# A four-layer decoder trunk on eight cores: a bank, some squares and one item's keys, values and h in other places

## The edit

The fifth z group goes to bank 1 and the sixth to bank 0. In the second attention layer the squares of output chunks 6 and 7 stand behind the next item's second pair of exps, and the sum of the final norm one unit later. Keys and values of item 1 are made behind the z groups of item 0 and no longer inside item 0; half of h of item 1 is made by VectorE; the squares of item 1 stand between the copies of q. Two output groups of item 14 stand ahead of the last item's units. In the last stretch ScalarE does the eight scalings of item 14 behind its last Ln and Exp. In the pooling tiles the four parts of one job of VectorE are placed after groups 0, 1, 1, 2 and not 1, 1, 2, 2.

```diff
+PRE = (("rb", LAST - 1, 0), ("rb", LAST - 1, 1))
+FILL = {0: (("rb", LAST - 1, 2), ("rb", LAST - 1, 3)), 1: (("rb", LAST - 1, 4),), 2: (("rb", LAST - 1, 5),),
+        3: (("rb", LAST - 1, 6),), 4: (("rb", LAST - 1, 7),), 5: (), 6: (("rb", LAST, 0, 0), ("rb", LAST, 0, 1)),
+        7: (("st", "F", LAST - 1), ("rb", LAST, 0, 2), ("rb", LAST, 0, 3))}
...
-Z_BANK = (0, 6, 2, 3, 0, 1, 6, 7)
+Z_BANK = (0, 6, 2, 3, 1, 0, 6, 7)
...
     if i < 0:
-        return {7: range(8)}
+        return {5: (0, 1, 2), 6: (3, 4, 5), 7: (6, 7)}
     if i + 1 < 8:
         return {2: (0, 1), 3: (2,), 4: (3, 4, 5), 5: (6,), 7: (7,)}
-    return {2: (0,), 3: (1,), 4: (2,), 5: (3,), 6: (4, 5), 7: (6, 7)}
+    return {3: (0, 1), 4: (2,), 5: (3, 4), 6: (5,), 7: (6, 7)}
...
@@ the order of TensorE
-                    if u == 1 and i - 1 >= 8:
+                    if u == 2 and i - 1 >= 8:
                         norm_sum(("st", "F", i - 1), ("F", i - 1))
-                    if 0 <= i + 1 < 8:
+                    if 0 <= i + 1 < 8 and i:
                         if u == K_AT:
                             k_group(i + 1, TB)
...
-                    if c == (0 if attn else 3) and i + 2 < NI:
+                    if c == 0 and i + 2 < NI:
                         norm_sum(("st", i + 2), ("B", i + 2))
                     if c == 1 and attn:
                         turn(i, 7)
+                if i < 0:
+                    k_group(1, TB)
+                    v_group(1, TB)
...
+            for key in PRE:
+                out_b(key[1], key[2])
             for u in range(8):
                 if u < 7:
                     scores(LAST, u + 1, 0)
@@ ScalarE
+                    if u == 0 and i - 1 >= 8:
+                        for c in range(6, 8):
+                            act.wait_ge(s_rb, RB[(i - 1, c)])
+                            squares_b(("F", i - 1), c, xq[(i - 1) % 2])
-                    if u == 1 and i - 1 >= 8:
+                    if u == 2 and i - 1 >= 8:
...
-                for c in range(8):
+                for c in range(0, 8, 2 if i < 0 else 1):
                     if i + 2 < NI:
                         shifted(("B", i + 2), "h", c, h, layer_of(i + 2), TB)
...
                 if 8 <= i < LAST - 1:
-                    for c in range(4, 8):
+                    for c in range(4, 6):
                         act.wait_ge(s_rb, RB[(i, c)])
                         squares_b(("F", i), c, xq[i % 2])
...
-                    if hf == 1:
-                        x = xq[(LAST - 1) % 2][:, c, :]
-                        act.wait_ge(s_yp, c + 1)
-                        act.activation(out=x, in_=x, func=AF.Copy,
-                                       scale=vecs_sb[:, V_FG + c:V_FG + c + 1]).then_inc(s_yg, 1)
...
+            for c in range(8):
+                x = xq[(LAST - 1) % 2][:, c, :]
+                act.wait_ge(s_yp, c + 1)
+                act.activation(out=x, in_=x, func=AF.Copy, scale=vecs_sb[:, V_FG + c:V_FG + c + 1]).then_inc(s_yg, 1)
@@ VectorE
-                    if gi in (1, 2) and (l, t, 0) in VJOBS:
-                        ad_job(VJOBS[(l, t, 0)], 2 * gi - 2)
-                        ad_job(VJOBS[(l, t, 0)], 2 * gi - 1)
+                    if (l, t, 0) in VJOBS:
+                        for k in ((0,), (1, 2), (3,), ())[gi]:
+                            ad_job(VJOBS[(l, t, 0)], k)
...
-                    if u == 0 and i - 1 >= 8:
+                    if u == 1 and i - 1 >= 8:
                         add_squares(("F", i - 1), 1, xsq2, TB)
...
+                if i < 0:
+                    dve.wait_ge(s_mm, MM[("zb", 0, 7)])
+                    dve.wait_ge(s_tmp, TMP[(("B", 1), 7)])
+                    dve.wait_ge(s_ad, AD[("ad", 2, 5)])
+                    for c in range(1, 8, 2):
+                        dve.tensor_scalar(out=h[:, c, :], in0=xn[:, c, :], scalar1=gs[:, 16 + c:17 + c],
+                                          scalar2=mods[:, shift_col(2) + c:shift_col(2) + c + 1],
+                                          op0=ALU.mult, op1=ALU.add).then_inc(s_hd, 1)
+                    kv_out(1, TB)
+                    v_out(1, TB)
...
+            for key in PRE:
+                residual_b(key[1], key[2])
```

More of the change, by code:

```diff
@@ L36 @@
 LAST = NI - 1
-FILL = {0: (("rb", LAST - 1, 0), ("rb", LAST - 1, 1)), 1: (("rb", LAST - 1, 2), ("rb", LAST - 1, 3)),
-        2: (("rb", LAST - 1, 4),), 3: (("rb", LAST - 1, 5),), 4: (("rb", LAST - 1, 6),), 5: (("rb", LAST - 1, 7),),
-        6: (("rb", LAST, 0, 0), ("rb", LAST, 0, 1)), 7: (("st", "F", LAST - 1), ("rb", LAST, 0, 2), ("rb", LAST, 0, 3))}
+PRE = (("rb", LAST - 1, 0), ("rb", LAST - 1, 1))
+FILL = {0: (("rb", LAST - 1, 2), ("rb", LAST - 1, 3)), 1: (("rb", LAST - 1, 4),), 2: (("rb", LAST - 1, 5),),
+        3: (("rb", LAST - 1, 6),), 4: (("rb", LAST - 1, 7),), 5: (), 6: (("rb", LAST, 0, 0), ("rb", LAST, 0, 1)),
+        7: (("st", "F", LAST - 1), ("rb", LAST, 0, 2), ("rb", LAST, 0, 3))}
 V_NG, V_KVG, V_FG, V_AS = 0, 32, 40, 48
-Z_BANK = (0, 6, 2, 3, 0, 1, 6, 7)
+Z_BANK = (0, 6, 2, 3, 1, 0, 6, 7)
 K_AT, V_AT = 2, 4
@@ L240, in build_nc @@
                 group(("t", i, 7), (7,))
+        if i < 0:
+            group(("k", 1), "p")
+            group(("v", 1), "p")
         for c in range(8):
@@ L246, in build_nc @@
                 group(("rb", i, c), (O_BANK[c],))
+    for key in PRE:
+        group(key, "p")
     for u in range(8):
@@ L291, in made @@
             return [("kv", c) for c in range(8)]
+        if f == ("B", 1):
+            return [("kv", c) for c in range(8)] + [("h", c) for c in range(0, 8, 2)]
         if f[0] == "B" and f[1] < 8:
@@ L389, in build_nc @@
         s_h = sem("s_h")
+        s_hd = sem("s_hd")
         s_u = sem("s_u")
@@ L719, in _ @@
                         if u == 0:
-                            pe.wait_ge(s_h, H[(("B", i + 1), "h", 7)])
+                            pe.wait_ge(s_h, H[(("B", i + 1), "h", 6 if i == 0 else 7)])
+                            if i == 0:
+                                pe.wait_ge(s_hd, 4)
                             if (i + 1) % 8 == 0:
@@ L1034, in _ @@
                     expo(LAST, u + 1, 1)
[L1035 to L1039, removed]
+                for key in (FILL[u - 1] if u else PRE):
+                    if key[:2] == ("rb", LAST - 1):
+                        act.wait_ge(s_rb, RB[key[1:]])
+                        squares_b(("F", LAST - 1), key[2], xq[(LAST - 1) % 2])
             act.wait_ge(s_yf, YF[(LAST - 2, 7)])
@@ L1368, in _ @@
                 for key in FILL[u]:
[L1369 to L1372, removed]
+                    if key[0] == "rb" and key[1] == LAST:
                         residual_half(key[2], key[3])
-                    else:
+                    elif key[0] == "rb":
                         residual_b(key[1], key[2])
@@ L1377, in _ @@
                     normalize(LAST, u)
+                if u == 6:
+                    add_squares(("F", LAST - 1), 0, xsq, TB)
+                    add_squares(("F", LAST - 1), 1, xsq2, TB)
             gate(LAST, 6)
@@ L1503, in n_in @@
             def n_in(i):
-                sp.wait_ge(s_h, H[(("B", i - 1), "h", 7)])
+                sp.wait_ge(s_h, H[(("B", i - 1), "h", 6 if i == 2 else 7)])
+                if i == 2:
+                    sp.wait_ge(s_hd, 4)
                 sp.dma_start(out=xn[:], in_=item(i)).then_inc(s_nl, 16)
```

## The computation

```python
for l in range(DEPTH):                                   # 4 layers: 2 pooling, 2 attention
    shift, scale, gate = jnp.split(c_act @ ada_w[l] + ada_b[l], 3, axis=-1)
    if l < N_A:
        h = modulate(rmsnorm(x, norm_g[l]), shift, scale)
        y = pool_mixer(h, a_w_in[l], a_w_group[l], a_scale[l], a_w_out[l])
    else:
        if l == N_A:      # one K/V for both attention layers, 2 key/value heads of 64
            kb, vb = shared_kv_blocks(x, c_act, kv_norm_g, kv_ada_w, kv_ada_b, w_kv)
        h = modulate(rmsnorm(x, norm_g[l]), shift, scale)
        # q, z = h @ w_in; o = windowed attention(q, kb, vb) with sinks; y = (o * silu(z)) @ w_out
        y = swa_sink_mixer(h, kb, vb, pos_bias, mask, b_w_in[j], b_sinks[j], b_w_out[j])
    x = x + gate[:, None, :] * y
return rmsnorm(x, final_g)
```

## The kernel as it stood

| what | value |
|---|---|
| time, median of 3 runs | 2473.85 us (2472.35 to 2581.92) |
| profiled execution: its own time, and span of the slowest core | 2474.51 us, 2473.2 us |
| TensorE matmul, VectorE, ScalarE busy | 2344.8, 1698.4, 1357.7 us |
| chain that ended last | PE 77%, DVE 13%, issue 4%, ACT 3%, DMA 2% |
| TensorE busy from 777 to 1477 us (pooling) | 694.56 of 700 us |
| TensorE busy from 1477 to 1570 us (start of attention) | 75.99 of 93 us, granted clock 0.93 |
| TensorE busy from 1570 to 2030 us | 452.16 of 460 us |
| TensorE busy from 2030 to 2400 us (second attention layer) | 347.14 of 370 us |
| TensorE busy from 2400 to 2474 us | 48.68 of 74 us, granted clock 0.84 |
| the k group, the v group of item 1 | 1.89 us, 1.95 us |
| two exps of a unit, one copy of q, one square, one output group | 1.94, 0.60, 0.6, 1.9 us |
| one scaling by the final gain on ScalarE in the last stretch | 0.70 us |

### One profiled run, no edit

One profiled execution on the slowest core, in us unless ns is written; L12 is line 12 of the kernel. 1 busy time (PEld: TensorE's weight loads), 2 busy tenths in 40 slices (PEclk: granted clock), 3 DMA queues, 4 the chain that ended last, 5 costly groups with the idle time before them and its releaser, 6 DMA issues.

```text
span 2473.2 us, 41013 instructions; the slowest of 8 cores (2467.0 to 2473.2 us)
## 1 busy us (share of the span) xinstructions
PE 2344.8 (95%) x13898; PEld 1148.9 (46%) x14022; DVE 1698.4 (69%) x2586; ACT 1357.7 (55%) x2054; POOL 52.1 (2%) x88
## 2 busy tenths in 40 slices
PE   2999999999999999999999999799999999999986
PEld 1444444444445444444444454344444444444444
DVE  0656665787788767888788873556666666777656
ACT  2544444444344543444434346777777677777764
POOL 1000000000000000000000000000000000000001
PEclk7999999999999999999999999899999999999998
DMA  9963433223327724223442366122333752233311
GB/s 178 171 138 68 103 89 89 56 77 98 96 47 188 146 62 98 46 69 81 98 83 50 78 145 173 69 103 103 106 129 132 178 140 70 103 120 120 134 72 69
DMA packets 50472, 258.25 MB, mean 104 GB/s; under 512 B 6624, under 2 KB 27104, under 8 KB 33120
## 3 DMA queue, kind: packets, MB, share of 16 engines
q1 hardware_dynamic: 40048, 181.70, 21.5%
q0 software_dynamic: 10224, 73.93, 19.1%
HBM read 257.05 MB, written 72.48 MB: 133 GB/s over the span
## 4 chain that ended last, share of the span: by engine, by line
PE 77%; DVE 13%; issue 4%; ACT 3%; DMA 2%; DVEq 0%; another core or an unknown queue 0%; POOL 0%; ACTq 0%; POOLq 0%
PE pb L645 16%; PE pb L612 14%; PE pb L618 12%; PE pb L707 8%; PE pb L746 8%; PE pb L725 8%; DVE sA L1169 3%; DVE m L1188 3%; PE pb L678 2%; PE pb L691 2%; PE pb L521 2%; DMA W<-ada 2%; DVE sB L1169 2%; DVE sB L1182 1%; DVE aux L1091 1%
## 5 line engine op out<-in xcount | busy, mean ns | idle before, releaser
L612 PE MATMUL pb<-h,W 128*128 128x476 bf16 (+1 forms) x2304 | 474.3, 365 | 10.8 <-DMA W<-wz 7.7
L645 PE MATMUL pb<-m,W 128*128 128x476 bf16 (+1 forms) x2304 | 469.9, 362 | 9.5 <-DVE m L1188 9.5
L618 PE MATMUL pb<-h,W 128*128 128x476 bf16 (+1 forms) x2304 | 471.5, 363 | 0.0
L612 PEld LDWEIGHTS pb<-h,W 128*128 128x128 bf16 x2304 | 225.4, 98 | 248.2 <-issue 15.7
L645 PEld LDWEIGHTS pb<-m,W 128*128 128x128 bf16 x2304 | 222.3, 97 | 250.8 <-issue 15.1
L894 ACT ACTIVATE v<-pb,vecs_sb 128x476 f32<-128x476 f32 (+1 forms) x256 | 167.4, 654 | 309.7 <-PE pb L612 309.5
L618 PEld LDWEIGHTS pb<-h,W 128*128 128x128 bf16 x2304 | 225.1, 98 | 234.7
L970 ACT ACTIVATE pe<-pb 128x1024 bf16<-128x1024 f32 x256 | 247.9, 1021 | 58.5 <-PE pb L678 55.8
L916 ACT ACTIVATE sz<-pb 128x476 bf16<-128x476 f32 (+1 forms) x288 | 159.4, 563 | 182.3 <-PE pb L618 178.4
L725 PE MATMUL pb<-h,W 128*128 128x512 bf16 x961 | 232.3, 382 | 11.8 <-ACT q L986 5.5
L746 PE MATMUL pb<-h,W 128*128 128x512 bf16 x1008 | 227.8, 381 | 11.3 <-ACT szb L1009 10.4
(11 more groups left out here) (131 smaller groups left out, 2364.3 us busy)
## 6 DMA issues: line engine op xcount, KB each, us to landing
xn<-x SPq DMA_DIRECT2D x16, 2048.0 KB, 9.0
xq<-x SPq DMA_DIRECT2D x16, 2048.0 KB, 8.8
aux<-adaT POOLq DMA_DIRECT2D x22, 1024.0 KB, 10.2
x<-xq SPq DMA_DIRECT2D x16, 1024.0 KB, 11.0
xA<-xT SPq DMA_DIRECT2D x8, 1904.0 KB, 9.3
x<-xA SPq DMA_DIRECT2D x16, 952.0 KB, 3.8
xA<-x SPq DMA_DIRECT2D x8, 1904.0 KB, 8.8
y<-xq SPq DMA_DIRECT2D x14, 1024.0 KB, 4.0
```

The lines of the kernel that those rows point to most:

```text
L612: i_ = pe.matmul(pb[:, b, :T], lhsT=w[:, k * 512 + j * 128:k * 512 + (j + 1) * 128], rhs=h[:, k, :T], start=(k == 0), stop=(k == 7))
L618: i_ = pe.matmul(pb[:, b, :T], lhsT=w[:, 4096 + k * 512 + j * 128:4096 + k * 512 + (j + 1) * 128], rhs=h[:, k, :T], start=(k == 0), stop=( ...
L645: i_ = pe.matmul(pb[:, b, :T], lhsT=w[:, (kk % 8) * 1024 + c * 128:(kk % 8) * 1024 + (c + 1) * 128], rhs=m[:, kk, :T], start=(n == 0), sto ...
```

## On the chip

The kernel now needs 0.54% less time.

The changed kernel took 2458.67 and 2460.32 us, the kernel before 2471.53 to 2474.13 us: a ratio of 0.9946, 95% interval 0.9922 to 0.9969, or some 13 us. (Executions in which one die ran at a lower granted clock are left out on both sides, three of the changed kernel's five among them, and where the pooling jobs are tried alone only the other die is read.)

The account below looks back on a forecast made before the run. TensorE was taken to bound the kernel, with only its short waits in attention and at the end to win: 6.9 + 3 + 9 + 4.5 - 3.5, about 20 us, so 2454 us, 8 in 10 between 2445 and 2465.

Parts of the forecast that it names:

- The bank: Second attention layer: the fifth z group's 6 waits for the first Silu go in bank 1, about 6.9 us gained.
- The moved squares: Head of each of six items: squares behind the exps free some 1.1 us of waits; half counted, 3 us gained.
- Item 1's keys, values and h: Start of attention: earlier norm of item 1, and k and v groups filling a gap, gain about 9 us.
- The last item: Two output groups fill the 2.74 us gap, 4.5 us gained; scalings behind last Ln and Exp give 3.5 us back.
- The pooling jobs: Pooling tiles: jobs stay ahead of the same last product on a VectorE without idle time, so nothing gained.
- The strongest way to slower: ScalarE holds every second-layer unit, item 0 waits for keys, stores end 4 us later: 2477 us; slower by over 2% 0.01.

## Looking back

### Why the prediction was mostly right, and where its terms were off

The forecast was 2454 us, a gain of 20 us, between 2445 and 2465; measured were 2458.67 and 2460.32 us, a gain of 13 us. **The main cause of the gain is the bank of the fifth z group:** with this one line changed alone, the kernel gave 10.6 of the 13.55 us that the whole change gives from the first product of m of the pooling tiles to the end, and took 2461.49 and 2463.14 us. The rest of the change brought 8 us more and lost 5 of them again.

- **The bank.** The forecast said that six waits of TensorE for the first Silu, 6.9 us, would go, since in bank 1 the fifth group needs only the Ln of a norm. Right: the list of waits has none left in the second attention layer, and with the bank alone items 10 to 15 lost 6.50 us and what follows 1.26. The forecast named the one such wait at the start of attention, but gave the bank no part in it: with the bank alone it went from 3.56 us to 0.93 and 0.74, the four groups behind it ran in 7.2 us and no longer in 8.4, since the granted clock stayed at 1.00 where it had been 0.50 (slowest core), and the stretch from the first z group of item 0 to that of item 1 lost 3.0 us.
- **The moved squares.** The forecast counted 3 us of gain, half of the waits of 1.1 us at the head of each of six items; of these only some 0.7 us stood in the sums of the norms, to which it put them all, the rest in a wait for an exp. That step failed: with squares and sum put back, items 7 to 15 were 1.9 us shorter than with the whole change. The waits for exps went, from 3.0 to 0.2 us, but the sum of the final norm, one unit later, takes a bank that unit 0's transposed output still holds; VectorE reads it out (the gate) only after its own sum of squares, and TensorE waits 1.3 us for that in six items, 7.8 us: the sums of all norms wait 9.4 us now and waited 6.9 before. Its waits for copies of q on ScalarE grew too, from 0.8 to 2.8 us; that the squares, now two to a unit, hold up these copies is read from the order of the program and not shown by itself.
- **Item 1's keys, values and h.** The forecast counted 9 us for the start of attention; measured were 5.2 us, of which the bank gives 3.0 alone, so that the move itself is left with 2.2, a difference and not a run of its own. The order of events was as forecast, with its new waits, but not the clock: behind the wait of 3.76 us for the keys' input, the keys and, on the slowest core, most of the values ran at a granted clock of 0.50 and took 3.57 and 3.07 us, where 1.9 each had been counted. With 17 useless matmuls in that wait they took 1.89 and 1.95 us, and the stretch of item 0 fell by 3.2 us more, to 8.4 us below the kernel before. The Trainium skill (TensorE: Matmul & The Clock Gate, the section on the HAM clock gate) says that the array is throttled unless activity releases it, and that the gate has only two settings; the stretch at 0.50 and the filled wait at 1.00 agree.
- **The last item.** Two output groups in the gap ahead of its units were forecast to bring 4.5 us and the scalings behind the last norm to take 3.5 back. Right in mechanism, smaller in size: from the last item's first z group to the end, the kernel with the scalings put back between the last squares took 81.33 us, against 84.38 with the whole change and 84.28 with the bank alone, so the two parts are worth about 3.0 us each, the first by difference, and cancel. The last norm was ready 3.2 us sooner for nothing: the span ends when 4 MB of stores have run, at 334 to 401 GB/s without a pause, and they start when the first half of item 14 is scaled. The Trainium skill (DMA: Bandwidth & Descriptors, Specifications) gives a limit of about 358 GB/s for one core at the memory; the 347 GB/s of a stretch in which only stores run is close to it, but single stretches of 2 us ran at 401 here, and at 430 with the scalings put back, above it.
- **The pooling jobs.** The forecast said that they bring nothing, because VectorE does the same work without idle time ahead of the same product. That step failed by 2.7 us: with the job parts moved alone, the pooling stretch fell from 1397.9 to 1395.2 us. VectorE was not without gaps: a copy that waits for a product of m started 1.26 us after the product's start, an independent job part 1.06 us after it. These 0.2 us in each of eleven tiles show as the distance of two starts and not as idle time.

So two terms, the squares and the start of attention, were too large by 5 and 4 us, the last item's two together by 1 us; the pooling jobs gave 2.7 us that had been put at nothing, and the bank of the second layer 0.9 more than counted. The sum was off by 6 us out of 20. In part the errors cancelled, which is luck: without the 2.7 us that it did not foresee the time would have been some 2462 us (an estimate from these terms), near the end of the range.

The strongest way to slower that the forecast named, with ScalarE, the keys and the last stores each costing time, to 2477 us, did not come. Each of its parts did, in a smaller size: squares and sum cost 1.9 us, item 0 waited 3.76 us for the keys' input, and the scalings cost 3.0 us at the end. The bank alone gave 10.6 us against them.

### What to carry to other kernels

Ask of each wait at a PSUM group who has to read the bank's last holder, and where that reading stands in its engine's program: one swapped bank gave most of this change, and one sum moved into a bank with a late reader took 1.3 us in each of six items. Price work that is moved behind a wait at the clock that the wait leaves behind: the keys took 3.57 us and not 1.89. At the end of a kernel, order the work by when the first store can start, and see that the next store's data is ready when it ends: with the scalings between the squares, the first store began 4.1 us earlier and the end came 2.9 us earlier.

### What the runs showed of the hardware that was not expected

- After 3.76 us without a matmul the granted clock was 0.50, and keys and values took 3.57 and 3.07 us; on five other cores of the same execution it rose between them, with values at 1.95 us. The stretch from item 0 to item 1 took 54.9 to 55.3 us on these five and 57.2 to 57.3 on the three where values took 2.95 to 3.07 us.
- 17 useless matmuls (3.83 us) in that wait made the same stretch shorter by 3.2 us, from 55.92 to 52.72.
- On VectorE a copy that depends on the product of m ahead of it started 1.26 us after the product's start, an independent job part 1.06 us after it (the product takes 1.15 us).
